# Gate products of a recurrent head: one shared weight tile of 64 rows per head, two banks, each read by ScalarE in two halves

**Profile.** The page is one execution under the profiler, slowest core; times in us unless marked ns, Lnnn a source line. Parts: engine busy times, 40 slices in busy tenths (PEclk is TensorE's granted clock), DMA queues, the critical chain, the costliest instruction groups (busy, mean ns, idle before and its releaser), DMA issues.

```text
span 2555.0 us, 33915 instructions
## 1 busy us (share of the span) xinstructions
PE 2463.9 (96%) x13514; PEld 2212.7 (87%) x13514; DVE 969.5 (38%) x1587; ACT 618.9 (24%) x1149; POOL 283.9 (11%) x276
## 2 busy tenths in 40 slices
PE   5999999999999999999899999999999999999995
PEld 4778877878888888888798998999999999999995
DVE  6665764332121121123765665554211211211224
ACT  4243244222031121122323123232200200200211
POOL 0000001212212222222100000000000000000000
PEclk9999999999999999999999999999999999999998
DMA  5322234434444344444422222142223232222323
GB/s 190 104 94 95 84 100 165 146 124 141 134 146 148 128 143 148 144 160 176 125 104 67 67 66 81 60 152 74 91 83 99 82 98 83 88 93 82 99 82 106
DMA packets 86622, 284.34 MB, mean 111 GB/s; under 512 B 14096, under 2 KB 17296, under 8 KB 86544
## 3 DMA queue, kind: packets, MB, share of 16 engines
q1 hardware_dynamic: 41472, 151.01, 17.7%
q0 software_dynamic: 27648, 100.68, 12.1%
q10 hardware_dynamic: 17424, 31.57, 3.5%
HBM read 171.54 MB, written 111.68 MB: 111 GB/s over the span
## 4 chain that ended last, share of the span: by engine, by line
PE 92%; DVE 5%; ACT 2%; issue 1%; ACTq 1%; DVEq 0%
PE bank L419 28%; PE bank L421 28%; PE bank L420 28%; PE aux L479 3%; PE aux L552 1%; PE aux L468 1%; DVE a_lo L1237 1%; PE aux L508 1%; ACT s_in L617 1%; PE aux L531 1%; PE aux L530 1%; DVE xc L1195 1%; PE aux L484 1%; DVE xy L971 0%; PE aux L432 0%
## 5 line engine op out<-in xcount | busy, mean ns | idle before, releaser
L419 PE MATMUL bank<-a_hi,w_hi 128*128 128x358 f32 (+2 forms) x2560 | 925.5, 362 | 37.6 <-DVE a_lo L1237 20.5
L421 PE MATMUL bank<-a_hi,w_lo 128*128 128x358 f32 (+2 forms) x2560 | 908.7, 355 | 0.0
L420 PE MATMUL bank<-a_lo,w_hi 128*128 128x358 f32 (+2 forms) x2560 | 908.4, 355 | 0.0
L419 PEld LDWEIGHTS bank<-a_hi,w_hi 128*128 128x128 f32 x2560 | 485.8, 190 | 89.9 <-POOL w_lo L374 22.6
L421 PEld LDWEIGHTS bank<-a_hi,w_lo 128*128 128x128 f32 x2560 | 486.5, 190 | 46.2
L420 PEld LDWEIGHTS bank<-a_lo,w_hi 128*128 128x128 f32 x2560 | 486.3, 190 | 45.5 <-issue 1.5
L419 PE MATMUL bank<-b_hi,w_hi 128*128 128x512 f32 (+2 forms) x1280 | 453.2, 354 | 0.0
L420 PE MATMUL bank<-b_lo,w_hi 128*128 128x512 f32 (+2 forms) x1280 | 452.8, 354 | 0.0
L421 PE MATMUL bank<-b_hi,w_lo 128*128 128x512 f32 (+2 forms) x1280 | 452.3, 353 | 0.0
L1324 DVE TENSOR_TENSOR xy<-xy,bank 128x356 f32 (+3 forms) x160 | 94.5, 591 | 564.5 <-PE bank L421 564.5
L374 POOL TENSOR_TENSOR w_lo<-w_st,w_hi 128x1024 fp32r<-128x1024 f32 x74 | 180.2, 2435 | 1034.1 <-ACT w_hi L617 1034.1
(11 more groups left out here) (156 smaller groups left out, 1503.7 us busy)
## 6 DMA issues: line engine op xcount, KB each, us to landing
w_st<-in_wall SPq DMA_DIRECT2D x96, 512.0 KB, 4.2
kept_hi<-w_hi SPq DMA_DIRECT2D x96, 512.0 KB, 4.9
kept_lo<-w_lo SPq DMA_DIRECT2D x96, 512.0 KB, 5.7
w_hi<-kept_hi POOLq DMA_DIRECT2D x96, 512.0 KB, 3.8
w_lo<-kept_lo POOLq DMA_DIRECT2D x96, 512.0 KB, 4.6
xs<-in_xT ACTq DMA_DIRECT2D x8, 536.0 KB, 7.2
xy<-in_xT ACTq DMA_DIRECT2D x8, 536.0 KB, 7.1
xs<-in_xT ACTq DMA_DIRECT2D x16, 256.0 KB, 6.5
```

The source lines that it names most:

```text
L419: pe.matmul(ps, wh, xh, start=(j == 0), stop=False)
L420: pe.matmul(ps, wh, xl, start=False, stop=False)
L421: mm = pe.matmul(ps, wl, xh, start=False, stop=(j == 7))
```

**Old kernel.**

| | us |
|---|---|
| median of three runs (2553.91 to 2554.99) | 2554.12 |
| the profiled execution | 2556.64 |
| its span | 2555.0 |
| TensorE busy (matmuls), share of span | 2463.9 (96%) |
| VectorE busy | 969.5 (38%) |
| ScalarE busy | 618.9 (24%) |
| gate products, from one to the next: 512 columns / 358 columns | 0.86 / 0.60 |
| first gate read to end of last, first head pair of pass one | 82.58 to 85.85 |
| the same, second head pair of pass two | 1391.08 to 1394.56 |
| TensorE's waits at piece D for q, whole span | 8.1 in 4 waits |

**Task.**

```python
xc = conv_b + sum(xpad[:, j:j + T] * cw[j] for j in range(CONV_W))
xh = xc.reshape(Bn, T, A_HEADS, A_HEAD_DIM)                      # 8 heads of 64
r  = sigmoid(einsum('bthi,hij->bthj', xh, w_ra) + b_ra)
ig = sigmoid(einsum('bthi,hij->bthj', xh, w_rx) + b_rx)
log_a = -RG_C * r * softplus(-lam)
a  = exp(log_a)
bt = sqrt(-expm1(2.0 * log_a)) * ig * xc
_, hs = associative_scan(_lin_combine, (a, bt), axis=1)
y_a = hs * gelu(ga)
```

**Change tried.** The two gates' diagonal blocks of one head, 64 rows each, are loaded side by side into one tile w_gate: rows 0 to 63 hold [w_ra | w_rx] of the even head, rows 64 to 127 hold [w_rx | w_ra] of the odd head. For each token tile, product h contracts only the 64 rows of head h with all 128 columns and goes to a bank of its own. So both gates of one head are in one bank, and ScalarE reads each bank in two halves of 64 partitions; the half for ig goes to the other half of the partitions, with a bias tile turned the same way (b_rx_turned). The number of products (40) is unchanged. Two constant loads become six. ScalarE and VectorE wait for all gate banks, and ScalarE waits for the level 5 read before it reads level 6.

```diff
-        w_ra = sb("w_ra", [P, 4, P])
-        w_rx = sb("w_rx", [P, 4, P])
+        w_gate = sb("w_gate", [P, 4, P])
+        b_rx_turned = sb("b_rx_turned", [P, 4])
...
-                    pe.wait_ge(const_in, 16 * 3)
+                    pe.wait_ge(const_in, 16 * 7)
...
-                        for g, wt in enumerate((w_ra, w_rx)):
-                            ps = open_bank(a + 2 * t + g)
-                            pe.matmul(ps[:, 0:w], wt[:, i, :], xc[:, c0:c0 + w], start=True,
+                        for h in range(2):
+                            r_ = slice(64 * h, 64 * h + 64)
+                            ps = open_bank(a + 2 * t + h)
+                            pe.matmul(ps[:, 0:w], w_gate[r_, i, :], xc[r_, c0:c0 + w], start=True,
                                       stop=True).then_inc(aux_done, 1)
...
-            act.dma_start(w_ra[:, :, :], wra_d).then_inc(const_in, 16)
-            act.dma_start(w_rx[:, :, :], wrx_d).then_inc(const_in, 16)
+            for h in range(2):
+                r_, o_ = slice(64 * h, 64 * h + 64), slice(64 - 64 * h, 128 - 64 * h)
+                act.dma_start(w_gate[r_, :, r_], wra_d[r_, :, r_]).then_inc(const_in, 16)
+                act.dma_start(w_gate[r_, :, o_], wrx_d[r_, :, r_]).then_inc(const_in, 16)
+                act.dma_start(b_rx_turned[o_, :], par_d[r_, PC["b_rx"]:PC["b_rx"] + 4]).then_inc(const_in, 16)
...
                     nb = CH // (2 * x)
+                    drained(act, AUX[(p, f"L{DIRECT - 1}", i)])
                     filled(act, a)
...
-                        for g, (dst, b) in enumerate(((ta, "b_ra"), (ig, "b_rx"))):
-                            u = a + 2 * t + g
+                        for h in range(2):
+                            u = a + 2 * t + h
+                            r_, o_ = slice(64 * h, 64 * h + 64), slice(64 - 64 * h, 128 - 64 * h)
                             filled(act, u)
-                            fn(dst[:, c0:c0 + w], aux[u % 4][:, 0:w], ACT.Sigmoid,
-                               bias=col(b, i)).then_inc(aux_free[u % 4], 1)
-                    for t in range(NT[p]):
-                        drained(act, a + 2 * t)
+                            fn(ta[r_, c0:c0 + w], aux[u % 4][r_, 0:w], ACT.Sigmoid,
+                               bias=par[r_, PC["b_ra"] + i:PC["b_ra"] + i + 1])
+                            fn(ig[r_, c0:c0 + w], aux[u % 4][o_, 0:w], ACT.Sigmoid,
+                               bias=b_rx_turned[o_, i:i + 1]).then_inc(aux_free[u % 4], 1)
+                    for u in range(a, a + 2 * NT[p]):
+                        drained(act, u)
...
-                    for t in range(NT[p]):
-                        drained(dve, a + 2 * t + 1)
+                    for u in range(a, a + 2 * NT[p]):
+                        drained(dve, u)
```

**After the run.** The kernel now needs 1.5% more time.

The kernel after takes 2592.32 us (median of four, 2590.69 to 2592.89) against 2554.55 us (2553.91 to 2555.38): 37.8 us more, a ratio of 1.0147, 95% interval 1.0129 to 1.0164. Slower was forecast, but by 17 us.

What follows compares the result with a forecast made beforehand. The prediction took a chain ScalarE, VectorE, TensorE to bind the kernel more than TensorE itself. It summed 2554.1 + 15.5 (gate reads and shape switching) + 2.0 (start) = 2571.6 us and predicted 2571 us, between 2562 and 2578.

Steps and rivals of the forecast that it cites:

- Doubled reads through VectorE's queue: Gate reads in both passes: ScalarE reads each bank twice, delaying TensorE through VectorE's queue: 4 x 1.6 + 4 x 2.1 = +14.8 us.
- The length of eight and of twelve reads: Gate reads per head: 8 x 0.60 = 4.8 us instead of 3.3 (pass one), 12 x 0.47 = 5.6 instead of 3.5 (pass two).
- The start: Before ScalarE's first instruction at 11.15: four more DMA issues at 0.48 us each on its queue, +2.0 us.
- Switching the array's shape: TensorE at the gate products: about 0.1 us each for switching its array's shape, raising +14.8 to about +15.5 us.
- Packed products: Gate products of 64 rows: neighbours may run together, 0.86 us apart halved at best; TensorE only waits longer, nothing credited.
- The added wait for level 5: Wait before the level 6 read: should end before that read and cost nothing.
- The faster case: Paired products halve 28 us of gate matmuls, 64-partition reads cost little: -14 + 2 gives 2542 us; chance of faster 0.05.

**Why the prediction was right in its mechanism and wrong in its size.**

**Doubled reads through VectorE's queue: right, and the main cause.** The prediction said that ScalarE reads each gate bank twice, that VectorE's unbroken queue hands the delay on, and that TensorE has no slack for it in either pass. Twice as many narrow reads are the main cause of the slowdown: put alone into the kernel before, they made it take 2587.14 us against 2555.62, 31.5 of the 37.8 us. With the change kept whole except for single wide reads (the gates' values are then mixed up, the rest of the work is the same), the kernel took 2551.97 us. So the extra reads cost 40.4 us on top of the packed products and 31.5 without them; what makes the difference is not shown. TensorE's waits went from 8.1 to 24.4 us at the product that needs q (piece D), and from almost nothing to 11.8 us at the bank of the first Q tile in pass two. Between the two profiled spans, 35.7 us apart, the delay of piece D behind the gate products makes 25.2 us (forecast 14.8), slow clock behind waits and the rest about 8 (forecast nothing but 0.7 for switching the array's shape), and the start 2.3 (forecast 2.0).

**The length of eight and of twelve reads: the step that was mis-sized.** It was put at 8 x 0.60 = 4.8 us and 12 x 0.47 = 5.6 us, since starts of reads overlap. (4.8 less the 3.3 us of before is 1.5, not 1.6; this slip is 0.4 us in all.) In the kernel after the starts are 0.70 and 0.575 us apart: 8 x 0.70 = 5.6 and 12 x 0.575 = 6.9 us. The Trainium skill ("ScalarE: Activation LUTs", What ACT_TABLE_LOAD costs) has back-to-back activations overlap by about 93 ns. Wide reads agree, with 0.12 us: read twice at 128 partitions, the banks gave reads of 0.69 us at 0.57 us intervals, and the kernel took 2574.35 us. The reads in halves of 64 partitions do not overlap. With 0.27 us more at both ends (a first read 0.1 us later after the gate products begin, and 0.17 us idle ahead of the table load), the delay per head is 2.7 us in pass one (forecast 1.6) and 3.6 in pass two (forecast 2.1): 25.2 us in all instead of 14.8. A row of the kernel before shows reads of the same kind, and was not looked at. It is two copies, from partitions 0 to 31 and from 64 to 95, of 0.37 us each, in 0.74 us:

```profile
130.84 0.74 ACT L617 ACTIVATE attn<-aux 32x256 f32<-32x256 f32 x2
```

Few partitions alone do not explain it. In the same trace the next instruction starts 0.13 us before a read of 48 partitions ends, where both begin at partition 0:

```profile
1380.36 0.38 ACT L617 ACTIVATE s_in<-aux,o_ss 48x128 f32<-48x128 f32 x1
1380.61 0.52 ACT L617 ACTIVATE k<-f 128x358 f32<-128x358 f32 x1
```

**No term for TensorE's clock: missed.** The prediction let a wait cost its own length. Toward the end of 6.04 us of idle time the granted clock fell to 0.50 (1.2 GHz), and TensorE then worked at that level for more than 5 us. This was so in all four heads of pass one, and for a shorter time after waits of 2.96 us in three heads of pass two. The kernel before had a shorter fall in two heads of pass one, behind waits of 2.0 us. The Trainium skill ("TensorE: Matmul & The Clock Gate", Part 1) has the clock at 1.2 GHz after idleness and at 2.4 GHz after sustained work; the trace agrees with both levels. From the two traces about 8 us of the loss is of this kind (4.5 us inside pass two's stretches, the rest mostly behind piece D). That such idle time costs more than its length is shown: with otherwise useless matmuls put into the waits the kernel took 2576.03 us instead of 2592.32. Part of these 16.3 us are falls that the kernel before had too.

**The start: right in kind, its term somewhat small.** Four more issues at 0.48 us each were put at 2.0 us. The first sum of squares came 2.35 us later. But six half-width loads of 0.62 to 0.65 us replace two of 0.48, so ScalarE begins 2.8 us later; it would be 3.0, but the issues of x ahead of them took 0.2 us less, which varies from run to run. The first sum of squares varies too: it comes at 42.37, 42.37 and 43.60 us in the three traces with two gate loads, and at 45.13, 45.95 and 46.31 in the three with six. No run changes the loads alone.

**Switching the array's shape.** It was put at 0.1 us each. The first gate product starts 0.33 us after the matmul ahead of it, where 0.24 us lay between them before. No run isolates what this costs.

**Packed products: right in pass one, a little too hard in pass two.** The prediction gave them no credit in pass one, since TensorE then only waits longer for q. They do run together. The first product to the next transposes is 1.4 us shorter per head in pass one, and the wait for q swallows it. The Trainium skill ("TensorEngine Tiling (Array Packing)", Key Properties) has different tiles work in parallel, and the trace agrees: four products in 1.9 us instead of 3.4. In pass two, six banks on four buffers made TensorE wait 0.69 and 0.28 us for the slow reader between products. With single wide reads it reached the next transposes 0.7 us earlier per head there, and that kernel ended 3.7 us below the one before, so the forecast of no gain at all was a little too hard on them.

**The added wait for level 5: right.** With it and all other added waits kept, and only the reads put back to one per bank, nothing was lost.

**The faster case.** It asked that narrow reads be nearly free. Their length was that of a wide read (0.68 against 0.69 us), so it fell.

**What to carry to other kernels.**

Ask which engine reads a bank, and how often, before packing matmuls: here 1.4 us per head saved on TensorE became a wait, while the reader's extra instructions went into a queue with no slack. A read of 64 partitions took ScalarE as long as one of 128 (0.68 against 0.69 us at 512 columns), so reading a bank in two halves doubles the time. Take the spacing of such reads from rows that move between partitions in the same way: reads of whole banks overlapped, and reads in halves did not. And where a change lengthens a wait of TensorE to several microseconds, look at the granted clock behind it in the windows, and add the slow stretch to the sum.

**What the hardware showed that was not expected.**

- Reads of PSUM in halves of 64 partitions start 0.70 us apart at a length of 0.69 (512 columns) and 0.575 at 0.555 (358). Reads of 128 partitions start 0.57 and 0.44 apart at the same lengths. The number of partitions alone is not the reason, since a read of 48 overlaps the instruction behind it by 0.13 us. From each half to the next, the first partition of the input or of the output changes, and it does so between the two copies of 32 as well; whether that is the reason no run shows.
- A DMA issue for a load of 64 partitions takes 0.62 to 0.65 us on ScalarE's queue, against 0.45 to 0.48 for one of 128. Whether width or the cut rows of the source make the difference is open, as b_rx_turned and w_gate both have 64 partitions and both take that long.
- Useless matmuls in the waits made the kernel 16.3 us faster, since the granted clock behind them stayed at 1.00.
